# Turning the compression's pages on VectorE as 32x32 blocks, all pages gathered by GpSimd

## The diff under test

Page tiles are no longer turned by TensorE through PSUM. One VectorE transpose of 128 x 2048 elements turns a whole group, keys and values together, block by block of 32x32, from `pairs` to `xT`. So that the blocks suffice, partition i of a tile holds token 4 (i mod 32) + i // 32 of its page, and the weights and the positional rows are loaded in a matching order. Each page comes by one indirect DMA of 128 rows of 1 KB, with a row index for each partition from a table that is computed during the projection; GpSimd issues all 512, SyncE none. The copies from PSUM fall away on both engines; the copy of the results (`leave`) and their stores move to ScalarE. The slot is free when VectorE has turned it. The cut diff:

```diff
+    c["half_row"] = (2.0 * (4 * (i % 32) + i // 32))[:, None].astype(np.float32)
 # BiasRows, during the projection
+        pool.dma_start(E.early_rows[:], E.page_table.rearrange("b n -> (b n)").unsqueeze(0).to_broadcast([128, DEC_BATCH * N_PAGES])).then_inc(E.early_rows_in, 16)
+        pool.dma_start(E.early_base[:], E.c_half_row).then_inc(E.early_rows_in, 16)
+        V.tensor_scalar(E.early_rows[:], E.early_rows[:], 2.0 * PAGE, E.early_base[:, 0:1], ALU.mult, ALU.add)
 # compress
-    pages_of = E.cache_nsa[0].rearrange("n p x g d -> n p (x g d)")
+    halves_of = E.cache_nsa[0].rearrange("n p (y x) g d -> (n p y) (x g d)", y=2)
-        pairs = sb("pairs", [128, SLOTS, 4, 2, 256])
+        pairs = sb("pairs", [128, SLOTS, 8, 256])
...
             def _(pool):
-                for n in range(1, len(source), 2):
-                    load(pool, n)
+                for n in range(1, len(source)):
+                    u, r = source[n]
+                    b, h = units[u][0], units[u][1]
+                    x = n % SLOTS
+                    if n >= SLOTS:
+                        pool.wait_ge(turned, n - SLOTS + 1)
+                    for y in range(8):
+                        at = N_PAGES * b + 32 * h + 8 * r + y
+                        nc.gpsimd.indirect_dma_start(pairs[:, x, y], None, halves_of, bass.IndirectOffsetOnAxis(E.early_rows[:, at:at + 1], 0)).then_inc(gathered[x], 16)
...
             def _(pe):
-                def turn(u, kv, q):
...
-                            last = nc.tensor.transpose(PS[:, at:at + 128], pairs[:, n % SLOTS, i, l, kv * 128:kv * 128 + 128], E.ident[:])
-                    last.then_inc(turned, 1)
...
-                    for l in range(2):
-                        hold(copied[l], all_turns(x))
+                    hold(turned, first_group[u + 1])
...
             def _(dve):
+                def turn(u, q):
+                    if q < rounds_of(u):
+                        n = first_group[u] + q
+                        hold(gathered[n % SLOTS], landed(n_gather, n))
+                        dve.wait_ge(p_in[n % SLOTS], landed(n_direct, n))
+                        dst = xT[:, u % 2, :, :, 32 * q:32 * q + 32].rearrange("p b c (y i) -> p y b i c", i=4)
+                        V.transpose(dst, pairs[:, n % SLOTS]).then_inc(turned, 1)
...
                 for x in range(NX):
                     u, kv = x // 2, x % 2
                     if x:
                         join(x - 1)
-                    if x + 1 < NX:
-                        even_differences(x + 1)
-                    if x:
-                        activate(x - 1)
-                    copies(u + 1, kv, 0)
-                    if x + 1 < NX:
-                        odd_differences(x + 1)
-                    copies(u + 1, kv, 1)
-                    if x:
-                        leave(x - 1)
-                    copies(u + 1, kv, 2)
-                    copies(u + 1, kv, 3)
+                    if kv:
+                        turn(u + 1, 2)
+                    if x:
+                        activate(x - 1)
+                    if kv:
+                        turn(u + 1, 3)
+                    if x + 1 < NX:
+                        even_differences(x + 1)
+                        odd_differences(x + 1)
+                    if not kv:
+                        turn(u + 1, 0)
+                        turn(u + 1, 1)
```

More of the change, by code:

```diff
@@ L111, in constants @@
     c["forced"] = np.repeat(np.concatenate([1 - forced, forced * FORCE], 0)[None], 64, 0)
-    c["halves"] = (np.arange(2)[:, None] == i[None] // 64).astype(np.float32)
+    c["half_row"] = (2.0 * (4 * (i % 32) + i // 32))[:, None].astype(np.float32)
     c["spread"] = (np.arange(8)[:, None] == (i % 32 // 16 * 4 + i % 4)[None]).astype(np.float32)
-    c["group_of"] = (np.arange(64)[:, None] // 16 == np.arange(4)[None]).astype(np.float32)
     t = np.arange(N_TOK)
@@ L572, in __init__ @@
         self.table = sb("table", [128, self.NP], mybir.dt.int32)
+        self.ones = sb("ones", [128, 128])
         self.after, self.after2 = sb("after", [128, 128]), sb("after2", [128, 128])
@@ L631, in tensor @@
                 nc.tensor.matmul(E.PS[:, 0:128], self.upto[:], rows, start=True, stop=True)
-                nc.tensor.matmul(E.PS[:, 256:384], E.ones[:], rows, start=True, stop=True)
+                nc.tensor.matmul(E.PS[:, 256:384], self.ones[:], rows, start=True, stop=True)
                 nc.tensor.matmul(E.PS[0:N_TOK, 128:144], self.seq_upto[:], self.lf[0:N_TOK, TILES, :], start=True, stop=True).then_inc(self.sums, 1)
@@ L734, in first @@
         V.memset(self.f[:, TILES, :], 0.0)
+        V.memset(self.ones[:], 1.0)
         dve.wait_ge(self.l_in[0], 16)
@@ L842, in first @@
     def first(self, dve):
-        self.nc.vector.memset(self.cmp_b[:, :, 63:120], NEG)
+        V, E = self.nc.vector, self.E
+        V.memset(self.cmp_b[:, :, 63:120], NEG)
+        dve.wait_ge(E.early_rows_in, 32)
+        V.tensor_scalar(E.early_rows[:], E.early_rows[:], 2.0 * PAGE, E.early_base[:, 0:1], ALU.mult, ALU.add)
     def scalar(self, act, job):
@@ L1367, in early_loads @@
     for k in range(2):
-        for f in range(2):
-            sp.dma_start(E.early_w[:, k, f], E.cmp_w1[0, k, 1024 * f:1024 * f + 1024].rearrange("(c p) h -> p c h", p=128)).then_inc(E.early_w_in, 16)
-    sp.dma_start(E.early_pe[:], E.cmp_pe[0].rearrange("k (c l) d -> (k c) (l d)", l=2)).then_inc(E.early_pe_in, 16)
+        v = E.cmp_w1[0, k].rearrange("(a q f d) h -> q f d a h", a=8, q=4, f=2)
+        for q in range(4):
+            dst = E.early_w[32 * q:32 * q + 32, k].rearrange("d u (s f) h -> d f (u s) h", f=2)
+            for f in range(2):
+                sp.dma_start(dst[:, f], v[q, f]).then_inc(E.early_w_in, 16)
+    v = E.cmp_pe[0].rearrange("k (a q) (f d) -> f (k a) q d", q=4, f=2)
+    for f in range(2):
+        sp.dma_start(E.early_pe[16 * f:16 * f + 16, :].rearrange("r (q d) -> r q d", q=4), v[f]).then_inc(E.early_pe_in, 16)
     sp.dma_start(E.early_w2[:], E.cmp_w2[0].rearrange("k h d -> h k d")).then_inc(E.early_w2_in, 16)
@@ L1386, in compress @@
     source = [(u, q) for u in range(NU) for q in range(units[u][2])]
[L1387 to L1390, removed]
+    n_gather = [0 if units[u][0] is None else 8 for u, q in source]
+    n_direct = [4 if units[u][0] is None else 0 for u, q in source]
+    landed = lambda v, n: 16 * sum(v[x] for x in range(n + 1) if x % SLOTS == n % SLOTS)
     ODD, EVEN = 0, 1
@@ L1398, in compress @@
         PS = E.PS
-        pairs = sb("pairs", [128, SLOTS, 4, 2, 256])
-        xT = sb("xT", [128, 2, 2, 2, 2, 8, 128])
-        xd = sb("xd", [128, 2, 2, 2, 8, 128])
+        pairs = sb("pairs", [128, SLOTS, 8, 256])
+        xT = sb("xT", [128, 2, 8, 8, 128])
+        xd = sb("xd", [128, 2, 2, 4, 4, 128])
         w1, w2, pe_rows = E.early_w, E.early_w2, E.early_pe
@@ L1411, in compress @@
         zero = sb("zero", [DEC_BATCH, 128])
-        (ready, setup, turned, hidden, tanh_ok, x_ok, silu, out_mm, made, junk, zeroed, diff_ok, both_mm, both_ok, pb_ok) = map(sem, (
+        (ready, setup, turned, hidden, tanh_ok, x_ok, silu, out_mm, made, junk, zeroed, even_ok, odd_ok, both_mm, both_ok, pb_ok) = map(sem, (
             "ready", "setup", "turned", "hidden", "tanh_ok", "x_ok", "silu", "out_mm", "made", "junk", "zeroed",
-            "diff_ok", "both_mm", "both_ok", "pb_ok"))
-        copied = [sem(f"copied{l}") for l in range(2)]
@@ L1416, in compress @@
-        p_in = [sem(f"p_in{x}") for x in range(SLOTS)]
+            "even_ok", "odd_ok", "both_mm", "both_ok", "pb_ok"))
+        gathered, p_in = ([sem(f"{n}{x}") for x in range(SLOTS)] for n in ("gathered", "p_in"))
         stored = [sem(f"stored{x}") for x in range(2)]
         zero_out = sem("zero_out")
[L1420 to L1460, removed]
+        def operand(x, e, l):
+            u, kv = x // 2, x % 2
+            return xT[:, u % 2].rearrange("p (k g f) c n -> p k g f c n", k=2, g=2)[:, kv, :, l % 2, 4 * e + l // 2]
@@ L1462, in hidden_ps, with difference @@
+        def difference(x, w, l):
+            return xd[:, x % 2, w].rearrange("p (g f) c n -> p g f c n", g=2)[:, :, l % 2, l // 2]
         def hidden_ps(x):
@@ L1473, in _ @@
             def _(sp):
[L1474 to L1481, removed]
+                v = E.HE[0:SEQ, KCMP:KCMP + 256].rearrange("(g t q) w -> q t g w", q=4, t=32)
+                for q in range(2):
+                    sp.dma_start(pairs[32 * q:32 * q + 32, 0], v[q]).then_inc(p_in[0], 16)
                 sp.wait_ge(zero_out, 32)
@@ L1487, in _ @@
             def _(pool):
[L1488 to L1491, removed]
-                for n in range(1, len(source), 2):
-                    load(pool, n)
+                for n in range(1, len(source)):
[7 more added lines that the diff above has]
+                        nc.gpsimd.indirect_dma_start(pairs[:, x, y], None, halves_of, bass.IndirectOffsetOnAxis(E.early_rows[:, at:at + 1], 0)).then_inc(gathered[x], 16)
```

(123 more changed lines are left out.)

## The program it belongs to

```python
def gather_pages(pool, page_table):
    g = pool[page_table]                       # 8 sequences x 64 pages of 128 tokens
    return g.reshape((g.shape[0], g.shape[1] * g.shape[2]) + g.shape[3:])

def nsa_compress(rows, pe, w1, w2):            # once for keys, once for values
    B, L, G, D = rows.shape                    # G = 2 heads, D = 64, float32
    r = CMP_LEN // CMP_STRIDE                  # 32 // 16
    n_chunk = L // CMP_STRIDE
    n_cmp = n_chunk - r + 1
    ch = rows[:, :n_chunk * CMP_STRIDE].reshape(B, n_chunk, CMP_STRIDE, G, D)
    blk = jnp.concatenate([ch[:, j:j + n_cmp] for j in range(r)], axis=2)
    blk = blk + pe[:, None, :].astype(blk.dtype)
    flat = jnp.swapaxes(blk, 2, 3).reshape(B, n_cmp, G, CMP_LEN * D)
    return jax.nn.silu(flat @ w1) @ w2         # 2048 -> 128 -> 64
```

## Baseline

| | us |
|---|---|
| time, median of 3 runs | 3228.6 (3217.3 to 3232.5) |
| span of the profiled execution | 3220.8 |
| compression: GpSimd's first instruction of it | 494.51 |
| compression: VectorE's last copy of it | 1007.17, for 0.42 |
| TensorE busy, whole span | 2828.0 (88%) |
| VectorE busy, whole span | 1737.9 (54%) |
| ScalarE busy, whole span | 981.0 (30%) |
| GpSimd busy, whole span | 604.2 (19%) |

### Its profile

The page is one execution under the profiler, slowest core; times in us unless marked ns, Lnnn a source line. Parts: engine busy times, 40 slices in busy tenths (PEclk is TensorE's granted clock), DMA queues, the critical chain, the costliest instruction groups (busy, mean ns, idle before and its releaser), DMA issues. The chain is left out here.

```text
span 3220.8 us, 61576 instructions
## 1 busy us (share of the span) xinstructions
PE 2828.0 (88%) x21549; PEld 1884.6 (59%) x21549; DVE 1737.9 (54%) x4397; ACT 981.0 (30%) x2342; POOL 604.2 (19%) x965
## 2 busy tenths in 40 slices
PE   7899997999997899986778768899888869999877
PEld 3344457999996566654445534666456646666633
DVE  3433236887874666553445565543376645555523
ACT  1000003343433666651123311000155523444311
POOL 0000003233220000001166442000111113333100
PEclk9999998999998999986878978999899979999989
DMA  4455587665552322335599774443323039999552
GB/s 165 160 199 189 185 297 172 152 160 147 141 143 59 97 75 78 80 83 180 212 297 312 229 244 144 150 152 112 92 63 86 28 105 370 353 363 352 207 224 79
DMA packets 335775, 558.52 MB, mean 173 GB/s; under 512 B 71712, under 2 KB 220264, under 8 KB 331885
## 3 DMA queue, kind: packets, MB, share of 16 engines
q1 hardware_dynamic: 252572, 343.66, 34.6%
q0 software_dynamic: 55024, 176.16, 17.4%
q10 hardware_dynamic: 27876, 34.76, 3.1%
HBM read 492.66 MB, written 118.25 MB: 190 GB/s over the span
## 5 line engine op out<-in xcount | busy, mean ns | idle before, releaser
L1429 ACT ACTIVATE cmp_xT<-PS 64x512 f32<-64x512 f32 x260 | 153.9, 592 | 651.9 <-PE PS L1512 650.4
L1544 PE MATMUL PS<-cmp_xd,early 128*128 128x256 f32 (+1 forms) x1088 | 259.8, 379 | 0.0
L1429 DVE COPY cmp_xT<-PS 64x512 f32<-64x512 f32 x260 | 179.2, 689 | 56.7 <-PE PS L1512 51.9
L1544 PEld LDWEIGHTS PS<-cmp_xd,early 128*128 128x128 f32 x1088 | 196.4, 195 | 20.3
L1449 POOL DMA_DIRECT2D cmp_pairs<-in_cache_nsa x256 | 151.5, 599 | 298.4 <-issue 285.7
L2225 POOL DMA_DIRECT2D s_fox_kv<-in_cache_fox x256 | 137.7, 538 | 258.4 <-PE PS L2509 209.3
L1231 DVE CUSTOM_DVE_ANT_0 pa_S<-PS,pa_tb 128x128 f32<-128x128 f32 (+3 forms) x352 | 134.4, 420 | 83.6 <-PE PS L1105 39.8
L1327 ACT ACTIVATE pa_S<-pa_S,pa_st 128x63 f32<-128x63 f32 (+8 forms) x288 | 155.9, 545 | 30.4 <-DVE pa_st L1254 30.1
L2225 POOL DMA_DIRECT2D s_sel_kv<-in_cache_nsa x256 | 137.6, 537 | 84.9 <-issue 66.5
L1512 PE MATMUL PS<-ident,cmp_pairs 128*128 128x128 f32 x1040 | 140.0, 280 | 12.6 <-DMA cmp_pairs<-HE 6.5
L2474 PE MATMUL PS<-ident,s_fox_kv 128*128 128x128 f32 x1024 | 138.7, 279 | 8.4 <-DMA s_fox_kv<-in_cache_fox 5.4
(11 more groups left out here) (539 smaller groups left out, 5648.9 us busy)
## 6 DMA issues: line engine op xcount, KB each, us to landing
s_fox_kv<-in_cache_fox POOLq DMA_DIRECT2D x256, 256.0 KB, 6.9
s_fox_kv<-in_cache_fox SPq DMA_DIRECT2D x256, 256.0 KB, 7.9
cmp_pairs<-in_cache_nsa SPq DMA_DIRECT2D x256, 128.0 KB, 4.1
cmp_pairs<-in_cache_nsa POOLq DMA_DIRECT2D x256, 128.0 KB, 4.2
s_sel_kv<-in_cache_nsa POOLq DMA_DIRECT2D x256, 128.0 KB, 5.1
s_sel_kv<-in_cache_nsa SPq DMA_DIRECT2D x256, 128.0 KB, 5.2
out_dil_sample<-in_cache_dil_w SPq DMA_DIRECT2D x8, 4088.0 KB
HE<-even_o ACTq DMA_DIRECT2D x56, 256.0 KB, 2.1
```

Of the source, the lines that this page charges most:

```text
L1429: last = nc.vector.tensor_copy(dst, x) if l else nc.scalar.activation(dst, x, ACT.Copy)
L1544: last = nc.tensor.matmul(dst, weight, src, start=(l == 0), stop=(l == 7))
```

## Expected

GpSimd's 512 gathers bound the compression: from 494.5 us, 543 us at 1.06 us each ends at 1037, plus some 30 us gives 1067, 59 us later than before: 3288 us, range 3165 to 3400.

## Timing with the edit

The kernel now needs 7.8% more time.

The kernel with the change takes 3482.7 us (median), against 3229.7 us before: a ratio of 1.078, with a 95% interval of 1.075 to 1.080. That is 253 us slower. One of the four runs with the change took 5313.0 us, for a reason that its record does not show; the ratio is taken from the other three, 3472.5 to 3488.4 us. The span of the profiled execution is 3486.6 us, 265.8 us more than before.

A forecast was written before the change was run, and what follows sets the result against it.

The forecast's parts named there:

- Which engine limits after the change: Compression stage: GpSimd, issuing all 512 page loads as indirect DMAs, sets the time in place of TensorE, which waits for pages.
- How far apart the gathers stand: GpSimd's 512 indirect page loads in compression: 0.97 to 1.3 us apart, 497 to 666 us; taken as 1.06 us, 543 us.
- a gather of 1.43 us cold: Indirect DMAs already in the trace before: 0.97 and 1.02 us when warm, 1.43 cold, with 0.30 us of issue before each.
- The forecast's own longest spacing: Upper end for GpSimd's gathers in compression: 1.3 us apart, 666 us for all 512.
- The strongest way to the other side: Compression's 1 KB-row gathers nearer 0.6 us; at 0.8 us, kernel at 3155 us; chance of faster by over 0.5%: 0.30.
- The turning on VectorE: Compression: 65 transposes of 128x2048 at 2.2 us, 143 us, against 179 us of copies lost; VectorE not slower than before.
- the 140 us of matmuls taken off TensorE: Compression: 1,040 turning matmuls leave TensorE; stage could shrink by about 125 to 140 us if nothing else became the limit.
- What follows the last gather: End of compression: last landing, last turn, two differences and two steps of products, some 30 us, from 1037 to 1067.

## Afterwards

### Why the prediction had the direction and the limit right and the size wrong

The main cause of the slowdown is that GpSimd alone issues 512 indirect DMAs, which take 720 us of its time, where the whole compression had taken 516 us. With the gathers alone put into the kernel before, it took 3501.1 us; with the turning on VectorE alone, 3185.4 us; with both, 3482.7 us; with neither, 3229.7 us.

- **Which engine limits after the change: right.** The forecast was that TensorE, the limit before, would wait for pages and that GpSimd's gathers would set the time. The trace shows TensorE at 51% and VectorE waiting 291 us for gathered pages.

- **How far apart the gathers stand: the step that failed.** The forecast took 1.06 us, 543 us for all, and so 3288 us, 59 us slower than before. Measured were 1.41 us and 720 us, which is 177 us more and nearly all of the miss of 195 us. Two things were in it. First, the rows of the kernel before already showed 0.97 and 1.02 us of work with 0.30 us of issue before each. The sum, 1.27 us, is what a steady stream has between two starts (measured: 0.95 + 0.30 = 1.25 us); the forecast named 0.97 to 1.3 us and then took, without a reason, a value in which the 0.30 us hardly counts. They do count: 155.7 us of issue stand before the gathers. That is 0.19 us times 512, about 97 us. Second, no term stood for what VectorE does to a gather. With the subtractions cut to one column the mean gather fell from 1.103 to 0.958 us and the kernel from 3482.7 to 3409.1 us: 74 us. The trace before already held a sign of this, which the forecast read otherwise: it called a gather of 1.43 us cold and left out the fourth of the trace, 1.59 us. Both begin while VectorE runs an instruction on two SBUF tensors (the first one's inputs are the activations and a row of norm weights), and both end 0.9 us after it:

```profile
2011.07 1.28 DVE L342 SCALAR_TENSOR_TENSOR odd_front<-odd_front,odd_st 128x1024 f32<-128x1024 f32 x1
2011.84 1.43 POOL L596 DMA_INDIRECT odd_L<-in_cache_fox_logf,odd_table  x1 [2.96 <-DMA odd_table<-in_page_table]
...
2145.35 1.69 DVE L371 TENSOR_TENSOR odd_wt<-odd_wt,odd_wa 128x1472 f32<-128x1472 f32 x1
2146.34 1.59 POOL L596 DMA_INDIRECT odd_L<-in_cache_fox_logf,odd_table  x1 [0.30 <-issue]
```

In the run with the subtractions cut short, the timing shifted so that the first gather of that place began beside no VectorE instruction: it took 1.04 us. So 1.43 us was not the price of a cold start.

- **The range failed with it.** Its upper end, 3400 us, left no room for a disturbance: with the subtractions out of the way the kernel takes 3409.1 us, so even a nearly undisturbed stream lies just beyond it. The forecast's own longest spacing, 1.3 us and so 666 us for all, comes by its sum to about 3411 us, outside the range too.

- **The strongest way to the other side: fell.** It supposed that a gather of 1 KB rows would come near to a plain load's 0.6 us. The gathers already in the kernel moved 8 KB rows in 0.97 us, those of 1 KB take 0.95 us, and half as many rows take 0.90 us. Neither bytes nor rows set it. Nor were 0.6 us the distance between two plain loads, as issue stands before each group of 8:

```profile
506.15 4.72 POOL L1449 DMA_DIRECT2D cmp_pairs<-in_cache_nsa  x8 [2.50 <-issue]
513.61 4.73 POOL L1449 DMA_DIRECT2D cmp_pairs<-in_cache_nsa  x8 [2.73 <-issue]
```

These groups start 7.46 us apart, 0.93 us for each load. An estimate from that: 512 plain loads on GpSimd alone would take 477 us, still less than the 516 us of the stage before; no run tried it.

- **The turning on VectorE: mis-sized, without harm here.** The forecast put a transpose of 128x2048 at 2.2 us, as long as a subtraction of that size, and 143 us for all. It takes 3.66 us, 238 us for all. Behind the gathers this cost little, since VectorE still waited 291 us for pages. With plain loads it is what limits: VectorE is 95% busy, and the 140 us of matmuls taken off TensorE gave back only 44 us. Per element of a partition that is 1.8 ns, against 1.1 ns for the subtraction. The Trainium skill, in "Vector Engine (DVE) Microarchitecture Reference", section 3.8, says that the transposing array keeps up one element per cycle and lane. If the subtraction's pace is taken for one element per cycle, the traces don't agree for the whole instruction, and the measurement decides; whether the array, the float32 data or the stride of the output is the reason was not tried.

- **What follows the last gather: about right.** The forecast had 30 us; the trace has 36 us, from the last gather's end at 1216.0 to the next stage at 1252.1 us.

### What to carry to other kernels

Price a stream of instructions by the distance between two starts, the gap included, times their number, and lay that beside the length of the stage before anything else: 512 gathers at 1.25 us were 640 us in a stage of 516 us. An indirect DMA cost nearly the same for 64 and for 128 rows, and for rows of 1 KB and of 8 KB, so it pays when each one moves much; page loads whose addresses can be had in registers were better split over two queues as plain DMAs. When a few samples of an instruction differ, look at what ran beside the long ones before calling them cold. When one change bundles two ideas, time each alone: here one was worth 44 us and the other cost 271 us.

### What the runs showed of the hardware

In the trace of the whole change, 62 of the 512 gathers begin while one of VectorE's subtractions of two SBUF tensors runs. One of them takes 0.95 us; the other 61 take 1.09 to 2.91 us, and each ends 0.82 us after the subtraction's end. Of the 182 that begin beside a transpose of 3.7 us, none takes over 0.99 us. The stage's first gather, 2.71 us, begins beside a sum of two SBUF tensors as well, so its length is not one of a cold start alone. The plain page loads of the kernel before took 598 ns in the median and 652 ns at most; of the 94 that begin while such a subtraction runs, none takes over 601 ns. The view of the tile `cmp_pairs` in that trace has (shortest, median and longest in ns):

```profile
L1449 POOL DMA_DIRECT2D cmp_pairs<-in_cache_nsa x256: 598/598/652, 498.5 to 945.3; - x128
```

The Trainium skill, in "SBUF — State Buffer", under "Who interferes with whom", says that a VectorE instruction with two SBUF inputs contends with a GpSimd instruction that reads SBUF, and not with one that only writes it. The traces agree: a gather has row numbers in SBUF to read, a plain load whose address is in a register has none, and a transpose has one input. That the reading of the row numbers is what waits was not tried by a run of its own.

The granted TensorE clock, 1.00 in the stretch before, was 0.76 in the same stretch after, with TensorE 51% busy, and 0.93 with plain loads, with 88%. With the gathers that cost little, as GpSimd set the pace until the last of them; what it cost with plain loads no run shows.
